# Product of u and the value weights taken unit by unit, and weight units prepared further ahead, in a hybrid attention layer

## The chip, the cores and the metric

One Trainium2 chip, all 8 cores, one program per core. The metric is the device time in microseconds of the slowest core, over whole executions. TensorE (PE) multiplies, with its weight loads in a row of their own (PEld), VectorE (DVE) and ScalarE (ACT) work on elements, GpSimd (POOL) and SyncE (SP) issue transfers.

## The reference, cut to what matters

One layer is run over a prompt of 512 frames and a stream of 32. The change lies in the second token mixer (gated linear attention, GLA), where its output is normed per head, gated and merged, and in the output projection and the feed-forward stage (FF) behind it.

```python
def _mix_projections(h, w_in, ...):
    qa, ka, va, qb, kb, vb, rb, a1, ga, gb = jnp.split(h @ w_in, SPLIT_POINTS, axis=-1)
    ...
def _gla(q, k, v, log_a, s0):
    ...
    att = jnp.einsum('bnthd,bnshd->bnhts', q_in, k_in) * causal
    o_intra = jnp.einsum('bnhts,bnshv->bnthv', att, vb)
    ...
    o = o_intra + jnp.moveaxis(o_inter, 0, 1)
    ...
def _merge(x, oa, ob, rb, ga, gb, g_ob, w_out):
    ob = _rmsnorm(ob, g_ob).reshape(B, T, D_MODEL) * jax.nn.silu(rb)
    m = jax.nn.sigmoid(ga) * oa + jax.nn.sigmoid(gb) * ob
    return x + m @ w_out
def _ffn(x, g, w_gate, w_up, w_down):
    h = _rmsnorm(x, g)
    return x + (jax.nn.silu(h @ w_gate) * (h @ w_up)) @ w_down
```

Widths: model 1024, 4 GLA heads with values of 256, FF width 2816.

## The kernel before

Each core owns 64 prompt rows and 4 stream rows (ROWS = 68) and computes the keys and values that its rows need itself. All weights come from memory in **units** of 128 x 1024 f32 (512 KB), in one fixed order: U_VB is the first of the 8 value units of GLA, U_OUT the first of 8 output units, U_FF the first of 66 FF units. Below, "V unit 7" is U_VB + 7, "output unit 3" is U_OUT + 3, "FF unit 6" is U_FF + 6.

Precision is kept by splitting: ScalarE copies a unit to its high part (`high_parts`, L773), VectorE subtracts that from the raw unit to get the low part, in place of the raw one (`low_parts`, L1036), and TensorE's `three` (L426 to L428) does high x high, high x low and low x high. Each of the three engines walks the units in order. `high_parts(end)` and `low_parts(end)` do all units up to `end` that aren't done yet, at the point of the program where they are called; so the calls, written by hand between the other steps, fix how far ahead each engine works and what its small steps stand behind. A raw slot is free for SyncE's next load, and a high slot for ScalarE's next copy, when TensorE has counted the unit in `unit_done` (RAW_AFTER, HI_AFTER). The high part of V unit 7 needs V unit 0 done, those of output units 0 and 1 have places of their own, and those of output units 2, 3, 4 need V units 1, 2, 3 done.

The stretch at issue runs as follows. For the values the product is turned round: u = (attention weights x rows of x), 8 pieces d of 128 rows for all four heads (xa_hi, xa_lo), and then o = u x V weights, with the product of the state and the decayed query (L650) added at each head's end. This is the product of u. TensorE takes it in two passes n (heads 0 and 1, heads 2 and 3), each in one bank of PSUM (MAIN[n], banks 3 and 0), a head in either half: all 8 k of one head, then all 8 of the other, with the four units of the pass. It counts the units in the second head.

Behind a pass come: the norm on ScalarE (`inverse_norms`, L957, then L783 and L784), the refinement and the merge on VectorE (`merge`, L1046 to L1049, L1301, L1305), four transposes on TensorE (`m_turn`, L657: the turn of m), the turned m's high part on ScalarE (`turned_high`, L964) and its low part on VectorE (`turned_low`, L1310). The output projection (`OUT_ORDER`) takes two units on the first turn before it asks for the second. `second_half` (L1333, L1335) adds x and makes h2 for each half, which is turned (L685) and split in the same way. Between the turns TensorE does transposes and products for the new state (L669, L740). The FF stage takes pairs of units: gate and up ("gu") of a block of 256 columns, first halves (gu 0, gu 1) and then second halves (gu 0, gu 1), where the fourth pair is FF units 6 and 7; then "turn" (L710) and "down", which adds into banks 3 and 0 in turn, three matmuls to each.

The order of VectorE's calls, before:

```python
low_parts(U_OUT)
...
merge(0)
low_parts(U_OUT + 2)
turned_low(0, OA_BANK[0], mthi_ok, mt_ok)
low_parts(U_OUT + 3)
merge(1)
low_parts(U_OUT + 4)
turned_low(1, OA_BANK[1], mthi_ok, mt_ok)
low_parts(U_OUT + 8)
...
second_half(0)
low_parts(U_FF + 2)
turned_low(0, 6, h2hi_ok, h2t_ok)
```

Of the kernel before, what the change touches and what calls it, by code (L numbers as in the profile page):

```python
# [32 lines left out]
KC = D // P  # L33
# [9 lines left out]
HEADS_B, DK, DV = 4, 128, 256  # L43
# [6 lines left out]
ROWS = OWN + OWN_S  # L50
# [18 lines left out]
U_A1, U_KB, U_WV, U_QB, U_KV, U_QA, U_GA, U_RB, U_GB, U_VB, U_OUT, U_FF = 0, 1, 5, 6, 10, 14, 22, 30, 38, 46, 54, 62  # L69
# [97 lines left out]
def layer_program(nc, x_tok, x_t, w_a1, w_units, w_a2, cols, rows, gffn, sections, consts, cache_kt, cache_v, state,  # L167
                  state_half, y, new_k, new_v, new_state_p, new_state_s):
    with ExitStack() as ctx:
# [28 lines left out]
        th = sb("th", [P, 2, T])  # L198
# [9 lines left out]
        st0, sth = sb("st0", [P, HEADS_B, DV]), sb("sth", [P, P])  # L208
# [3 lines left out]
        ps = ctx.enter_context(nc.psum_tensor("ps", [P, 8, 512], F32))  # L212
# [24 lines left out]
        u_hi, u_lo = h3(xa_hi), h3(xa_lo)  # L237
# [55 lines left out]
        MAIN = (3, 0)  # L293
        U_BANK = (4, 5, 6, 7)
        OA_BANK = (2, 1)
        FF_BANK, MT_BANK = (4, 1, 2), (5, 6)


# [55 lines left out]
        def unit(u, nk):  # L354

            return [t.rearrange("p (k c) -> p k c", k=nk) for t in (high_part(u), low_part(u))]
# [66 lines left out]
        def _(pe):  # L423
            def three(out, left, right, first, last):

                pe.matmul(out, left[0], right[0], start=first, stop=False)  # L426
                pe.matmul(out, left[0], right[1], start=False, stop=False)  # L427
                return pe.matmul(out, left[1], right[0], start=False, stop=last)  # L428
# [4 lines left out]
            def part(w, *at):  # L433
                return w[0][(slice(None), *at)], w[1][(slice(None), *at)]
# [55 lines left out]
            for j in range(NT):  # L490
                n = NTOK[j]
# [88 lines left out]
            for j in range(1, NT):  # L580
                n = NTOK[j]
# [51 lines left out]

            for n in range(2):
                pe.wait_ge(gate_ok, 5 + n)
                ws = [unit(U_VB + 4 * n + i, 2) for i in range(4)]
                for hh in range(2):
                    h = 2 * n + hh
                    out = ps[0:ROWS, MAIN[n], hh * DV:(hh + 1) * DV]
                    for k in range(KC):  # L640
                        if hh == 0:
                            if k % 2 == 0:
                                pe.wait_ge(lo_ready, U_VB + 4 * n + k // 2 + 1)
                            if n == 0:
                                pe.wait_ge(u_ok, k + 1)
                        l = (u_hi[:, k, h * ROWS:(h + 1) * ROWS], u_lo[:, k, h * ROWS:(h + 1) * ROWS])
                        mm = three(out, l, part(ws[k // 2], k % 2, slice(hh * DV, (hh + 1) * DV)), k == 0, False)
                        if hh == 1 and k % 2:
                            mm.then_inc(unit_done, 1)
                    mm = pe.matmul(out, qS0[:, h, :], st0[:, h, :], start=False, stop=True)  # L650
                mm.then_inc(o_done, 1)


# [4 lines left out]
                                      ident[0:ROWS, 0:ROWS])  # L658
                mm.then_inc(mt_done, 1)

            pe.wait_ge(on_ok, 1)
            pe.wait_ge(os_ok, 1)
            m_turn(0)

            pe.wait_ge(st_k, 1)
# [85 lines left out]
        def _(act):  # L751
# [8 lines left out]
            def high_parts(end):  # L760

                for u in range(at[0], end):
                    s = RAW_SLOT[u]
                    act.wait_ge(unit_in[s], 16 * RAW_SLOT[0:u + 1].count(s))
                    if u == U_OUT:
                        act.wait_ge(u_done, KC)
                    if HI_AFTER[u] > 0:
                        act.wait_ge(unit_done, HI_AFTER[u])
                    if u == U_A1:
                        act.activation(stack, raw_a1.unsqueeze(2).broadcast_to([P, KC, 5, RANK]), ACT.Copy)\  # L770
                            .then_inc(hi_ready, 1)
                    else:
                        act.activation(high_part(u), raw_part(u), ACT.Copy).then_inc(hi_ready, 1)  # L773
                at[0] = max(at[0], end)
# [173 lines left out]
                    high_parts(U_VB + d)  # L948
            def inverse_norms(n):

                high_parts(U_VB + 8 + 2 * n)
                act.wait_ge(o_done, n + 1)
                if n == 0:
                    act.wait_ge(gate_ok, 6)
                for hh in range(2):
                    h = 2 * n + hh
                    ins = act.activation(th[0:ROWS, n, hh * DV:(hh + 1) * DV], ps[0:ROWS, MAIN[n], hh * DV:(hh + 1) * DV],  # L957
                                         ACT.Square, accum_out=sso[:, h:h + 1])
                link(ins)
                inverse_root(ro[:, 2 * n:2 * n + 2], sso[:, 2 * n:2 * n + 2], 1.0 / DV, or_ok)  # L960
# [4 lines left out]
                    .then_inc(ok, 1)  # L965

            inverse_norms(0)
            high_parts(U_OUT + 3)
            turned_high(0, OA_BANK[0], mt_done, mthi_ok)
            inverse_norms(1)  # L970
            high_parts(U_OUT + 5)
            for i, (b, t, ts) in enumerate(((4, v_tok, vs_tok), (6, k_tok, ks_tok))):
                act.wait_ge(stt_done, i + 1)
                act.activation(t[:, 0:512], ps[:, b, :], ACT.Copy)
# [1 line left out]
                act.activation(ts, ps[0:DEC, b + 1, P:2 * P], ACT.Copy).then_inc(stt_ok, 1)  # L976
            turned_high(1, OA_BANK[1], mt_done, mthi_ok)

            high_parts(U_FF + 3)
            turned_high(0, 6, h2t_done, h2hi_ok)  # L980
            high_parts(U_FF + 6)
            turned_high(1, 7, h2t_done, h2hi_ok)
            act.wait_ge(x2_ok, 2)
            link(act.activation(g_swa, x2, ACT.Square, accum_out=ss2))
            inverse_root(r2, ss2, 1.0 / D, x2r_ok)
            act.preload_act_table_set(EXP_TANH)
            high_parts(U_FF + 8)
            act.wait_ge(r2_ok, 1)

            def gate_tanh(i):  # L990
# [28 lines left out]
        def _(dve):  # L1019
# [273 lines left out]
            def merge(n):  # L1293
                dve.wait_ge(or_ok, n + 1)
                two = slice(2 * n, 2 * n + 2)
                link(refine(sso[:, two], 1.0 / DV, ro[:, two], to[:, two]))
                if n == 0:
                    dve.wait_ge(gate_ok, 6)
                for h in range(2 * n, 2 * n + 2):
                    c = slice(h * DV, (h + 1) * DV)  # L1300
                    ins = dve.scalar_tensor_tensor(out=m_[:, c], in0=ps[0:ROWS, MAIN[n], (h % 2) * DV:(h % 2 + 1) * DV],  # L1301
                                                   scalar=ro[:, h:h + 1], in1=g_gla[:, c], op0=ALU.mult, op1=ALU.mult)
                link(ins)
                c = slice(n * 512, (n + 1) * 512)
                dve.tensor_tensor(m_[:, c], m_[:, c], g_swa[:, c], ALU.add).then_inc(m_ok, 1)  # L1305
# [3 lines left out]
                dve.wait_ge(hi_ok, n + 1)  # L1309
                dve.tensor_tensor(at4(tT_lo), ps[:, bank, 0:4 * ROWS], at4(tT_hi).bitcast(F32), ALU.subtract).then_inc(ok, 1)  # L1310

            low_parts(U_OUT)
            dve.wait_ge(oa_in, 16 * 9)
            dve.wait_ge(on_ok, 1)
            of_pair = g_swa.rearrange("p (a e d) -> p a e d", e=2, d=HD)
# [2 lines left out]
                                         in1=by_pair(o[0:ROWS, :]), op0=ALU.add, op1=ALU.mult).then_inc(oa_ok, 1)  # L1318
            dve.wait_ge(oa_ok, 2)
            merge(0)  # L1320
            low_parts(U_OUT + 2)
            turned_low(0, OA_BANK[0], mthi_ok, mt_ok)
            low_parts(U_OUT + 3)
            merge(1)
            low_parts(U_OUT + 4)
            turned_low(1, OA_BANK[1], mthi_ok, mt_ok)
            low_parts(U_OUT + 8)
            dve.wait_ge(own_in, 16)
# [1 line left out]
            def second_half(n):  # L1330
# [4 lines left out]
                dve.tensor_tensor(h2[:, c], x2[:, c], g_ffn[:, c], ALU.mult).then_inc(h2_ok, 1)  # L1335

            second_half(0)
            low_parts(U_FF + 2)
            turned_low(0, 6, h2hi_ok, h2t_ok)
            second_half(1)  # L1340
            low_parts(U_FF + 4)
            turned_low(1, 7, h2hi_ok, h2t_ok)

            dve.wait_ge(st_done, 1)
# [1 line left out]
            dve.wait_ge(st_done, 2)  # L1346
            dve.scalar_tensor_tensor(out=th[:, 1, 0:P], in0=sth[:, :], scalar=eS, in1=ps[:, 5, P:2 * P], op0=ALU.mult,
                                     op1=ALU.add).then_inc(st_ok, 1)
            low_parts(U_FF + 6)
            dve.wait_ge(x2r_ok, 1)  # L1350
            link(refine(ss2, 1.0 / D, r2, t2))
            dve.tensor_scalar(r2half, r2, 0.5, None, ALU.mult)
# [180 lines left out]
```

## Time and profile before

| | before |
|---|---|
| time, median of 3 runs | 284.2 us (283.58 to 312.66) |
| time of the profiled execution | 283.81 us |
| its span on the slowest core | 282.0 us |
| TensorE, VectorE, ScalarE busy | 259.2, 233.4, 205.5 us |
| weight loads of TensorE busy | 186.8 us |
| spans of the 8 cores | 280.1 to 282.0 us |

Times within the profile count from the span's start. A share of busy time is an average over stages; for one stage the windows are the view, and for one wait the timeline: start, duration, engine, line, operation, output <- input, and in brackets the idle time of the engine ahead of it with what ended it. A matmul's duration contains its drain, so that of two that follow each other the distance of the starts counts. A row "x2" merges two instructions.

### The profile page before, as it was taken

To read this page: it belongs to the slowest core of one execution; us is meant where nothing else is said; L and a number is where in the kernel's file an instruction comes from. 1 tells how busy PE (TensorE), PEld (TensorE's weight loads), DVE (VectorE), ACT (ScalarE), POOL (GpSimd) and SP (SyncE) were. 2 spreads that over 40 slices of the span, in tenths; PEclk is the share of its full clock that TensorE was granted. 3 is DMA by queue.
4 is the path that set the end of the run, shared out by engine and by line. 5 is a ranking of instruction groups with operands and counts; after the bars stand their busy time and mean duration, and the time that the engine had idled before them with its cause. 6 is when DMAs were issued, how large, how long until landed. Compare 5 with 4: busy or idle time off the path is not lost.

```text
span 282.0 us, 4079 instructions; the slowest of 8 cores (280.1 to 282.0 us)
## 1 busy us (share of the span) xinstructions
PE 259.2 (92%) x1470; PEld 186.8 (66%) x1470; DVE 233.4 (83%) x355; ACT 205.5 (73%) x331; POOL 11.7 (4%) x25
## 2 busy tenths in 40 slices
PE   0389998999999899989999999999999999999994
PEld 0389998767556578556988995655566566666652
DVE  2567637899999969999927579999999999999992
ACT  1758559989898895999426469678777977787950
POOL 0004000000000100000105000010000000000000
PEclk9999999999999999999999999999999999999999
DMA  6999998756797993599970799999999999999901
GB/s 126 321 344 321 322 341 256 237 154 188 202 292 209 317 324 132 146 314 334 350 220 5 192 304 328 338 341 341 335 324 327 327 334 329 352 322 320 332 22 42
DMA packets 21244, 75.15 MB, mean 266 GB/s; under 512 B 2878, under 2 KB 3168, under 8 KB 21096
## 3 DMA queue, kind: packets, MB, share of 16 engines
q1 hardware_dynamic: 20080, 71.90, 80.1%
q0 software_dynamic: 1120, 2.97, 3.4%
q8 instruction: 12, 0.20, 0.3%
q14 instruction: 8, 0.07, 0.1%
q10 hardware_dynamic: 24, 0.02, 0.0%
HBM read 74.18 MB, written 0.55 MB: 265 GB/s over the span
## 4 chain that ended last, share of the span: by engine, by line
PE 52%; DVE 25%; DMA 10%; ACT 7%; SPq 4%; issue 2%; DVEq 0%; ACTq 0%
PE ps L426 17%; PE ps L427 15%; PE ps L428 15%; DVE w_lo L1036 11%; DMA w_raw<-w_units 10%; SPq L373 2%; ACT work L912 1%; DVE work L1229 1%; ACT th L834 1%; ACT th L829 1%; ACT th L828 1%; ACT big L826 1%; DVE xa_lo L1036 1%; DVE kp_lo L1036 1%; DVE qAT_lo L1036 1%
## 5 line engine op out<-in xcount | busy, mean ns | idle before, releaser
L1036 DVE TENSOR_TENSOR w_lo<-w_raw,w_hi 128x1024 fp32r<-128x1024 f32 x66 | 77.9, 1217 | 11.6 <-ACT w_hi L773 7.4
L773 ACT ACTIVATE w_hi<-w_raw 128x1024 fp32r<-128x1024 f32 x66 | 66.5, 1049 | 8.3 <-DMA w_raw<-w_units 5.6
L426 PE MATMUL ps<-w_hi,xa_hi 128*68 128x512 f32 (+2 forms) x120 | 44.7, 372 | 4.4 <-DVE w_lo L1036 3.1
L428 PE MATMUL ps<-w_hi,xa_lo 128*68 128x512 f32 (+2 forms) x120 | 43.5, 362 | 0.0
L426 PE MATMUL ps<-w_hi,glaq_r 128*68 128x512 f32 x96 | 38.1, 397 | 1.4 <-DVE glaq_r L1359 0.7
L428 PE MATMUL ps<-w_hi,glaq_r 128*68 128x512 f32 x96 | 37.7, 393 | 0.0
L427 PE MATMUL ps<-w_lo,xa_hi 128*68 128x512 f32 (+2 forms) x92 | 33.9, 368 | 0.0
L427 PE MATMUL ps<-w_lo,glaq_r 128*68 128x512 f32 x70 | 27.6, 394 | 0.0
L426 PEld LDWEIGHTS ps<-w_hi,xa_hi 128*68 128x68 f32 (+1 forms) x120 | 17.2, 143 | 14.1 <-DVE w_lo L1036 4.9
L428 PEld LDWEIGHTS ps<-w_hi,xa_lo 128*68 128x68 f32 (+1 forms) x120 | 17.1, 143 | 7.5
L426 PEld LDWEIGHTS ps<-w_hi,glaq_r 128*68 128x68 f32 x96 | 13.2, 138 | 10.6 <-issue 1.6
L428 PEld LDWEIGHTS ps<-w_hi,glaq_r 128*68 128x68 f32 x96 | 13.2, 138 | 8.9
L427 PEld LDWEIGHTS ps<-w_lo,xa_hi 128*68 128x68 f32 (+1 forms) x92 | 13.0, 141 | 5.6
L458 PE MATMUL ps<-xa_hi,w_hi 128*80 128x272 f32 x8 | 3.5, 439 | 11.4 <-DVE w_hi L1033 11.4
L427 PEld LDWEIGHTS ps<-w_lo,glaq_r 128*68 128x68 f32 x70 | 9.7, 138 | 5.5
L1003 ACT ACTIVATE glaq_r<-ps 128x136 fp32r<-128x136 f32 x11 | 3.1, 283 | 13.9 <-PE ps L710 13.9
L426 PE MATMUL ps<-xa_hi,w_hi 128*128 128x272 f32 x40 | 11.9, 298 | 0.8 <-DVE w_lo L1036 0.7
L1036 DVE TENSOR_TENSOR xk_lo<-xk_raw,w_hi 128x1024 fp32r<-128x1024 f32 x10 | 11.8, 1218 | 0.5 <-ACT w_hi L773 0.5
L427 PE MATMUL ps<-xa_lo,w_hi 128*128 128x272 f32 x40 | 11.7, 292 | 0.0
L426 PE MATMUL ps<-xb_hi,w_hi 128*128 128x272 f32 x40 | 11.7, 292 | 0.0
L428 PE MATMUL ps<-xa_hi,w_lo 128*128 128x272 f32 x40 | 11.6, 290 | 0.0
L428 PE MATMUL ps<-xb_hi,w_lo 128*128 128x272 f32 x40 | 11.6, 289 | 0.0
(328 smaller groups left out, 630.1 us busy)
## 6 DMA issues: line engine op xcount, KB each, us to landing
w_raw<-w_units SPq DMA_DIRECT2D x79, 512.0 KB, 9.4
xk_raw<-w_units SPq DMA_DIRECT2D x13, 512.0 KB, 10.4
xb_raw<-w_units SPq DMA_DIRECT2D x8, 512.0 KB, 10.4
xa_raw<-w_units SPq DMA_DIRECT2D x8, 512.0 KB, 10.5
qAT<-w_units SPq DMA_DIRECT2D x7, 512.0 KB, 9.6
kv<-w_units SPq DMA_DIRECT2D x6, 512.0 KB, 12.3
xk_raw<-x_tok SPq DMA_DIRECT2D x2, 1024.0 KB, 16.8
xa_raw<-x_t SPq DMA_DIRECT2D x2, 544.0 KB, 7.2
```

The costliest lines, as they stand in the source:

```text
L373: sp.dma_start(raw_part(u), w_a1 if u == U_A1 else w_units[u - 1]).then_inc(unit_in[RAW_SLOT[u]], 16)
L426: pe.matmul(out, left[0], right[0], start=first, stop=False)
L427: pe.matmul(out, left[0], right[1], start=False, stop=False)
L428: return pe.matmul(out, left[1], right[0], start=False, stop=last)
L458: mm = pe.matmul(ps[0:STACK, a, 0:TH], w, x, start=k == 0 and i == 0, stop=k == KC - 1 and i == 1)
L773: act.activation(high_part(u), raw_part(u), ACT.Copy).then_inc(hi_ready, 1)
L826: act.activation(halves(la[:, h, :]), ps[:, 0:2, 0:TH], ACT.Relu, scale=-1.0, bias=neg_b_a[:, h:h + 1])\
L828: link(act.activation(halves(th[:, 0, :]), ps[:, 0:2, 0:TH], ACT.Abs, bias=b_a(h)))
L829: ins = act.activation(th[:, 0, :], th[:, 0, :], ACT.Exp, scale=-1.0)
L834: act.activation(th[:, 1, :], th[:, 0, :], ACT.Ln, bias=one[:, :]).then_inc(z_ln, 1)
L1003: act.activation(mid_hi[:, i % 2, :, :].rearrange("p c n -> p (c n)"), ps[:, MT_BANK[i % 2], 0:2 * ROWS], ACT.Copy).then_inc(midhi_ok, 1)
L1036: dve.tensor_tensor(low_part(u), raw_part(u), high_part(u).bitcast(F32), ALU.subtract)\
```

## The change

In each pass the loop over k is now the outer one: at each k three matmuls for the pass's first head and three for the second, each head in a bank of its own (O_BANK: 3 and 2, then 0 and 1). A unit is counted when both heads have used it; the two state products come at the end of the pass. Banks 2 and 1 held the output of the attention (OA_BANK), so the waits for its readers (on_ok, os_ok) move ahead of the product. ScalarE's and VectorE's calls from there to the FF stage ask for one or two units more at each point.

```diff
+        O_BANK = ((3, 2), (0, 1))
...
             for n in range(2):
                 pe.wait_ge(gate_ok, 5 + n)
-                ws = [unit(U_VB + 4 * n + i, 2) for i in range(4)]
+                if n == 0:
+                    pe.wait_ge(on_ok, 1)
+                    pe.wait_ge(os_ok, 1)
+                for k in range(KC):
+                    if k % 2 == 0:
+                        pe.wait_ge(lo_ready, U_VB + 4 * n + k // 2 + 1)
+                    if n == 0:
+                        pe.wait_ge(u_ok, k + 1)
+                    w = unit(U_VB + 4 * n + k // 2, 2)
+                    for hh in range(2):
+                        h = 2 * n + hh
+                        l = (u_hi[:, k, h * ROWS:(h + 1) * ROWS], u_lo[:, k, h * ROWS:(h + 1) * ROWS])
+                        mm = three(ps[0:ROWS, O_BANK[n][hh], 0:DV], l, part(w, k % 2, slice(hh * DV, (hh + 1) * DV)),
+                                   k == 0, False)
+                    if k % 2:
+                        mm.then_inc(unit_done, 1)
                 for hh in range(2):
                     h = 2 * n + hh
-                    out = ps[0:ROWS, MAIN[n], hh * DV:(hh + 1) * DV]
-                    for k in range(KC):
...
-                        if hh == 1 and k % 2:
-                            mm.then_inc(unit_done, 1)
-                    mm = pe.matmul(out, qS0[:, h, :], st0[:, h, :], start=False, stop=True)
+                    mm = pe.matmul(ps[0:ROWS, O_BANK[n][hh], 0:DV], qS0[:, h, :], st0[:, h, :], start=False, stop=True)
                 mm.then_inc(o_done, 1)
...
-            pe.wait_ge(on_ok, 1)
-            pe.wait_ge(os_ok, 1)
             m_turn(0)
...
-                high_parts(U_VB + 8 + 2 * n)
+                high_parts(U_VB + 10 + 2 * n)
                 act.wait_ge(o_done, n + 1)
...
             inverse_norms(0)
-            high_parts(U_OUT + 3)
+            high_parts(U_OUT + 5)
             turned_high(0, OA_BANK[0], mt_done, mthi_ok)
             inverse_norms(1)
-            high_parts(U_OUT + 5)
+            high_parts(U_OUT + 6)
...
-            high_parts(U_FF + 3)
+            high_parts(U_FF + 4)
             turned_high(0, 6, h2t_done, h2hi_ok)
-            high_parts(U_FF + 6)
+            high_parts(U_FF + 7)
...
-            high_parts(U_FF + 8)
+            high_parts(U_FF + 9)
...
-            low_parts(U_OUT)
+            low_parts(U_OUT + 1)
...
             merge(0)
-            low_parts(U_OUT + 2)
+            low_parts(U_OUT + 3)
             turned_low(0, OA_BANK[0], mthi_ok, mt_ok)
-            low_parts(U_OUT + 3)
+            low_parts(U_OUT + 5)
             merge(1)
-            low_parts(U_OUT + 4)
+            low_parts(U_OUT + 6)
             turned_low(1, OA_BANK[1], mthi_ok, mt_ok)
...
             second_half(0)
-            low_parts(U_FF + 2)
+            low_parts(U_FF + 3)
             turned_low(0, 6, h2hi_ok, h2t_ok)
             second_half(1)
-            low_parts(U_FF + 4)
+            low_parts(U_FF + 5)
             turned_low(1, 7, h2hi_ok, h2t_ok)
...
-            low_parts(U_FF + 6)
+            low_parts(U_FF + 7)
```

The readers of o (the norm's square on ScalarE, the merge on VectorE) take it from O_BANK.

## Rows read from the trace of the kernel before

**Rows 1.** The page: busy time, share and instructions of each engine.
```profile
PE 259.2 (92%) x1470; PEld 186.8 (66%) x1470; DVE 233.4 (83%) x355; ACT 205.5 (73%) x331; POOL 11.7 (4%) x25
```
**Rows 2.** Windows: length, engines' busy times (instructions), granted clock, DMA share, GB/s.
```profile
154.60:161.00 6.40, 6.40 (x53) 6.17 (x53) 3.35 (x4) 2.50 (x3) 0.00 (x0) 1.00 0.67 176
...
198.63:279.00 80.37, 79.22 (x356) 47.60 (x356) 73.53 (x86) 57.36 (x73) 0.00 (x0) 1.00 0.87 286
```
**Rows 3.** Timeline of TensorE behind the product: its starts at three waits.
```profile
171.78 0.40 PE L428 MATMUL ps<-xb_hi,glaq_r 128*68 128x512 f32 x1
172.48 0.47 PE L657 MATMUL ps<-cst,big 68*128 68x68 f32 x4 [0.30 <-DVE big L1305]
...
183.04 0.45 PE L426 MATMUL ps<-w_hi,glaq_r 128*68 128x512 f32 x1
...
191.50 0.40 PE L428 MATMUL ps<-w_hi,glaq_r 128*68 128x512 f32 x1
192.20 0.42 PE L426 MATMUL ps<-w_hi,glaq_r 128*68 128x512 f32 x1 [0.30 <-DVE xa_lo L1036]
...
197.89 0.40 PE L428 MATMUL ps<-w_hi,glaq_r 128*68 128x512 f32 x1
198.63 0.42 PE L426 MATMUL ps<-w_hi,glaq_r 128*68 128x512 f32 x1 [0.35 <-DVE w_lo L1036]
...
199.12 0.39 PE L428 MATMUL ps<-w_hi,glaq_r 128*68 128x512 f32 x1
199.35 0.39 PE L426 MATMUL ps<-w_hi,glaq_r 128*68 128x512 f32 x1
```
**Rows 4.** Timeline of VectorE, 160 to 200 us.
```profile
160.00 1.23 DVE L1036 TENSOR_TENSOR w_lo<-w_raw,w_hi 128x1024 fp32r<-128x1024 f32 x1 [2.59 <-ACT w_hi L773]
...
168.57 0.44 DVE L1310 TENSOR_TENSOR glaq_r<-ps,glaq_r 128x272 fp32r<-128x272 f32 x1 [1.03 <-ACT glaq_r L964]
168.93 1.21 DVE L1036 TENSOR_TENSOR w_lo<-w_raw,w_hi 128x1024 fp32r<-128x1024 f32 x1
170.06 0.16 DVE L1046 TENSOR_SCALAR sm<-sm 68x2 f32<-68x2 f32 x1
...
178.62 0.69 DVE L1333 TENSOR_TENSOR big<-ps,big 68x512 f32<-68x512 f32 x1
...
179.95 1.21 DVE L1036 TENSOR_TENSOR xb_lo<-xb_raw,w_hi 128x1024 fp32r<-128x1024 f32 x1
...
182.22 0.43 DVE L1310 TENSOR_TENSOR glaq_r<-ps,glaq_r 128x272 fp32r<-128x272 f32 x1
...
190.83 1.23 DVE L1036 TENSOR_TENSOR xa_lo<-xa_raw,w_hi 128x1024 fp32r<-128x1024 f32 x1
...
197.28 2.35 DVE L1036 TENSOR_TENSOR w_lo<-w_raw,w_hi 128x1024 fp32r<-128x1024 f32 x2
```
**Rows 5.** Timeline of TensorE in the product of u, start and first head's end.
```profile
154.61 0.34 PE L426 MATMUL ps<-w_hi,xa_hi 128*68 128x256 f32 x1
154.78 0.28 PE L427 MATMUL ps<-glaq_r,xa_hi 128*68 128x256 f32 x1
...
157.39 0.28 PE L428 MATMUL ps<-w_hi,xa_lo 128*68 128x256 f32 x1
157.51 0.59 PE L650 MATMUL ps<-st,glaq 128*68 128x256 f32 x2
157.75 0.47 PE L426 MATMUL ps<-w_hi,xa_hi 128*68 128x256 f32 x1
158.05 0.28 PE L427 MATMUL ps<-glaq_r,xa_hi 128*68 128x256 f32 x1
```
**Rows 6.** Timeline of ScalarE around the product of u.
```profile
137.38 1.26 ACT L942 ACTIVATE big<-ps,sm 32x64 f32<-32x64 f32 x4 [2.06 <-PE ps L618]
...
158.90 1.06 ACT L773 ACTIVATE w_hi<-w_raw 128x1024 fp32r<-128x1024 f32 x1 [2.75 <-PE ps L428]
...
169.62 0.20 ACT L784 ACTIVATE sm<-sm 68x2 f32<-68x2 f32 x1
```

More of the change, by code:

```diff
@@ L635, in _ @@
                 pe.wait_ge(gate_ok, 5 + n)
-                ws = [unit(U_VB + 4 * n + i, 2) for i in range(4)]
+                if n == 0:
[14 more added lines that the diff above has]
+                        mm.then_inc(unit_done, 1)
                 for hh in range(2):
                     h = 2 * n + hh
-                    out = ps[0:ROWS, MAIN[n], hh * DV:(hh + 1) * DV]
-                    for k in range(KC):
[L641 to L647, printed above, removed]
-                        if hh == 1 and k % 2:
-                            mm.then_inc(unit_done, 1)
-                    mm = pe.matmul(out, qS0[:, h, :], st0[:, h, :], start=False, stop=True)
+                    mm = pe.matmul(ps[0:ROWS, O_BANK[n][hh], 0:DV], qS0[:, h, :], st0[:, h, :], start=False, stop=True)
                 mm.then_inc(o_done, 1)
@@ L956, in inverse_norms @@
                     h = 2 * n + hh
-                    ins = act.activation(th[0:ROWS, n, hh * DV:(hh + 1) * DV], ps[0:ROWS, MAIN[n], hh * DV:(hh + 1) * DV],
+                    ins = act.activation(th[0:ROWS, n, hh * DV:(hh + 1) * DV], ps[0:ROWS, O_BANK[n][hh], 0:DV],
                                          ACT.Square, accum_out=sso[:, h:h + 1])
@@ L1300, in merge @@
                     c = slice(h * DV, (h + 1) * DV)
-                    ins = dve.scalar_tensor_tensor(out=m_[:, c], in0=ps[0:ROWS, MAIN[n], (h % 2) * DV:(h % 2 + 1) * DV],
+                    ins = dve.scalar_tensor_tensor(out=m_[:, c], in0=ps[0:ROWS, O_BANK[n][h % 2], 0:DV],
                                                    scalar=ro[:, h:h + 1], in1=g_gla[:, c], op0=ALU.mult, op1=ALU.mult)
```

## The prediction

> **What bounds the kernel now.** I read the page first, then windows by stage, then the timelines of the three engines in the stretch that the change touches. The page gives TensorE 92% of the span, VectorE 83%, ScalarE 73% [rows 1], but these are averages over stages. The windows show a dense TensorE where the change works: the product of u is busy throughout at the full clock (granted 1.00, the 2.4 GHz level), and its weight loads fill 6.17 of 6.40 us [rows 2]. So nothing can be gained there but time in which TensorE stands still or changes over.
>
> In TensorE's timeline the reader is to see three places behind it where it waits for VectorE [rows 3]. A matmul of 512 columns is followed by the next after 0.23 us (199.12 to 199.35). The second turn of m could so have started 0.24 after 171.78, at 172.02; it starts at 172.48: 0.46 lost. The fourth pair of FF units could have gone on at 191.73 and does at 192.20: 0.47. The first "down" could have started at 198.12 and does at 198.63: 0.5. At the last two the wait is for a low part that ends just before: 190.83 + 1.23, and the first of two from 197.28, + 1.22 [rows 4]. VectorE's timeline shows why: from the low part at 168.57 to there it works off one queue in program order, low parts of weight units mixed with the small steps on which TensorE waits, with nearly no gap. After 198.63 TensorE is the bound, busy for 79.22 of 80.37 us [rows 2]. Whatever makes VectorE meet the three earlier is worth at most 1.4 us.
>
> **Part 1, both heads at once.** The number of matmuls stays. One of 256 columns is followed by the next after 0.12 us (157.39 to 157.51). The state product at a head's end takes 0.24 (157.51 to 157.75), and the first matmul after it holds the next back to 158.05, 0.30 instead of 0.12: 0.18 for changing over [rows 5]. Now this is paid after each of four heads, then after each pair: 2 x 0.18 = 0.36 us saved, all of it on TensorE's path, as there is no gap to hide it. The first turn of m and its low part on VectorE (168.57 [rows 4]) follow from the product's end and move up by as much, to 168.21.
>
> The new cost is a change of PSUM bank after every three matmuls, 32 blocks where there were 4. The nearest rows are the "down" steps, which change bank in the same way: 199.12 to 199.35 crosses from one bank to the other and is 0.23 like the steps inside a bank [rows 3]. Against it, the entry into the product, which changes bank, shape and operands together, shows 0.17 (154.61 to 154.78) instead of 0.12 [rows 5]. So a change costs 0 to 0.05 us, 28 more of them 0 to 1.4. I take 0, since "down" is the same pattern. A gain is excluded, as the weight loads set the step.
>
> The Trainium skill (TensorE: Matmul & The Clock Gate, A second HAM failure mode: psum-queue depth-cycling) says that a stream which cycles through PSUM banks can idle so often between its groups that the clock swings between its two levels. The trace disagrees for the pattern nearest by: the stretch with all the later "down" steps has a granted clock of 1.00 [rows 2]. By that rule the product would run at the 1.2 GHz level, which is a rival below.
>
> The waits for on_ok and os_ok move ahead of the product. The later of the two follows four ScalarE copies that start at 137.38 and take 1.26 [rows 6], 16 us before the product, so they cost nothing; without that cover the whole product would stand behind them.
>
> **Part 2, units freed earlier.** A weight unit of V is now finished after 12 matmuls, at about 156.1, and not in the second head. ScalarE waited for the first of these until 158.90 [rows 6], 0.38 after the start of the matmul that signals; the twelfth now starts at 155.97, so ScalarE starts at some 156.35, 2.5 us sooner. The high parts of V unit 7 and output units 0 and 1 (about 0.95 each) are then done by 159.3, before the first norms ask for ScalarE at about 161.2. VectorE, idle for 2.59 us before 160.00 [rows 4], does V unit 7 and output unit 0 by 159.8. That is one unit of lead, 1.13 us (168.93 to 170.06 [rows 4]), for nothing. SyncE's loads wait for the same signals and start earlier; the timelines show no engine waiting for a load in this stretch, so I cost that at nothing.
>
> **Part 3, where the units are put on VectorE.** This term decides. Between the low part of the first turn and the second merge stood one unit, output unit 2 (168.93 to 170.06). Now two stand there, output units 3 and 4; ahead of that low part there are two as before (1 and 2 in place of 0 and 1). VectorE is idle for 1.03 us before that low part [rows 4] and stays idle there, as the program's order keeps the units behind it. So the lead isn't spent in the gap, but ahead of a step for which TensorE waits. ScalarE ends the second norms with 169.62 + 0.20 = 169.82 [rows 6], 0.24 before the merge starts, so it hides nothing more. The merge starts at 170.06 + 1.13 - 0.36 = 170.83, and from its start to the turn it takes 172.48 - 170.06 = 2.42 [rows 3, 4]. The turn starts at 173.25: **0.77 later**, after a wait of 1.6 us.
>
> The output product then runs as before, 0.77 later. VectorE has a unit less to do before the first half of x2 and waits some 2 us for TensorE there; that half starts at 178.62 + 0.77 = 179.39. Its two steps take 1.33 (178.62 to 179.95). Then come three low parts instead of two, 3.41 us, and only then the low part of the first turn of h2, at 184.13 instead of 182.22 [rows 4]. It takes 0.44, and TensorE follows some 0.1 behind it: 184.65. Now the FF stage starts at 183.04 [rows 3], held by the state products and not by that low part, which had 183.04 - 182.66 = 0.38 to spare. So the FF stage starts **1.61 later**, 0.84 of it a new wait.
>
> **Part 4, what the lead gives back.** From 184.13 on VectorE has one low part fewer to do. Its list from that step to the end of FF unit 10 took 182.22 to 198.50 = 16.28 [rows 4]. Less 1.13 for the unit, less 0.5 of idle that goes, plus some 0.25 of waiting for the second turn of h2 and 0.5 for the first tanh, both delayed by TensorE, it takes 15.4: end at 199.5. FF unit 6 is ready at about 191.5 and TensorE asks for it at 191.73 + 1.61 = 193.34: the wait of 0.47 is gone. The first "down" starts at 199.6 instead of 198.63: **0.97 later**; unit 10 again ends last there, by about 0.35. After it both engines follow the same program as before with the same lead, and TensorE, idle for 1.15 of the 80.37 us left, can't take it up [rows 2].
>
> **Sum.** The profiled execution took 283.81 us, 1.8 outside its span of 282.0; the median of the three runs is 0.4 above it. 283.81 + 0.97 = **284.8 us**, slightly slower, far inside the 2% that a measurement of this kernel can tell from no change.
>
> **Rivals.** (a) The lead pays: the second merge isn't held up, because something else than the low parts ends last ahead of it. Then the product's 0.36 and all three waits (0.46 + 0.47 + 0.5) go: 283.81 - 1.8 = 282.0. Half of it, the turn late but the FF entry in time, is 0.77 - 0.97 = -0.2: 283.6. For it speaks that VectorE does enter a unit ahead and that all three waits are for VectorE; against it, that both added units stand directly ahead of steps with 0.24 and 0.38 us to spare. (b) Slower by changes of bank: each costs 0.05, or the 0.12 of a whole step if nothing overlaps there, which 28 times is 1.4 to 3.4 on a stretch without a gap: 286.2 to 288.2. It decides from 0.03 a change on (0.9 us in all). (c) The clock falls to its lower level in the product: its 12.9 us (154.61 to 167.5) would double, 297.7, the only case beyond 2%. Against it stands the granted clock of 1.00 [rows 2]. (d) The change doesn't do what it says: ScalarE gets V unit 7 no earlier (its raw slot or another signal holds it), there is no lead, and the added units are pure delay. Then the 1.13 of part 4 isn't given back: 285.9.
>
> **How the numbers follow.** Forecast 0.60 (284.3 to 285.3), (a) 0.22 (282.0 to 283.8), (b) 0.09, (c) 0.03, (d) 0.06. The range goes from 282.6 to 286.4: the forecast, most of (a), (d) and the lower end of (b), some 8 in 10. Faster by over 2% (under 278.5) is in no case, 0.01 for what I haven't thought of; slower by over 2% is (c) with a little of that: 0.04; within 2% 0.95.
>
> **What would show it.** Right: a product 0.3 to 0.4 shorter with steps of 0.12; ScalarE's V unit 7 near 156.4; two low parts between the first turn's low part and the second merge; a wait of about 1.6 us before the second turn of m; three low parts ahead of the low part of h2, and a new wait of about 0.8 before the first FF unit; no wait in the fourth pair of FF units; a wait of some 0.4 before the first "down". Wrong: steps over 0.13 in the product; a merge that starts near 170; a granted clock under 1.00 in the product; or an FF entry without a wait, in which case the kernel is faster and I have misjudged VectorE's order.

## The result and the profile after

The changed kernel takes 285.09 us (median of 9 runs, 284.47 to 285.82), the kernel before 283.65 over its 9: ratio 1.0053, interval 1.0039 to 1.0066. It is slower by half a per cent, within 2%; forecast were 284.8 us and a range of 282.6 to 286.4. The profiled execution took 285.42 us, 283.5 of them its span. Each ratio and its interval leave out the runs in which some cores were granted a lower clock, while the medians are over all runs, so that a ratio is not the quotient of the two medians beside it; where a kernel had hardly any run at full clock, it is said below.

The page after answers to [rows 1]; busy times and counts are nearly what they were.

```profile
PE 259.1 (91%) x1470; PEld 187.1 (66%) x1470; DVE 233.4 (82%) x355; ACT 205.9 (73%) x331; POOL 11.6 (4%) x25
```

The same two windows of the kernel after (columns as in [rows 2]), the product of u and the FF stage. In the product TensorE is busy throughout at 1.00 as before, though it now changes bank every three matmuls; ScalarE and VectorE do more beside it, 5 and 7 instructions for 3 and 4. The stage behind is as dense as before.

```profile
154.60:161.00 6.40, 6.40 (x53) 6.12 (x53) 5.92 (x7) 4.39 (x5) 0.00 (x0) 1.00 0.57 170
...
198.63:279.00 80.37, 79.30 (x357) 47.64 (x356) 74.19 (x86) 58.99 (x74) 0.00 (x0) 1.00 0.86 286
```

TensorE's timeline after: the product, then the places of [rows 3]. Two things are to be seen. In the product the step is 0.12 across a bank too (155.16 to 155.28), and the 48 matmuls of a pass take 5.71 us (154.87 to 160.58) where 24 took 2.90 [rows 5]. But two state products in a row (the line x4) and the matmul behind them fill 0.98 us, 160.58 to 161.56, where before one of each filled 0.54, 157.51 to 158.05 [rows 5]. And behind it the wait of 0.30 before the second turn of m is now 1.43; the first FF unit waits 0.77, where it waited for nothing; the fourth pair of FF units goes on without a wait; the first "down" waits 0.36 as before.

```profile
154.87 0.34 PE L427 MATMUL ps<-w_hi,xa_hi 128*68 128x256 f32 x1
...
155.16 0.28 PE L429 MATMUL ps<-w_hi,xa_lo 128*68 128x256 f32 x1
155.28 0.28 PE L427 MATMUL ps<-w_hi,xa_hi 128*68 128x256 f32 x1
...
160.58 1.03 PE L655 MATMUL ps<-st,glaq 128*68 128x256 f32 x4
161.25 0.47 PE L427 MATMUL ps<-w_hi,xa_hi 128*68 128x256 f32 x1
161.56 0.28 PE L428 MATMUL ps<-w_lo,xa_hi 128*68 128x256 f32 x1
...
167.91 0.41 PE L662 MATMUL ps<-cst,big 68*128 68x68 f32 x4
...
173.83 0.46 PE L662 MATMUL ps<-cst,big 68*128 68x68 f32 x4 [1.43 <-DVE big L1308]
...
185.22 0.45 PE L427 MATMUL ps<-w_hi,glaq_r 128*68 128x512 f32 x1 [0.77 <-DVE glaq_r L1313]
...
193.59 0.40 PE L429 MATMUL ps<-w_hi,glaq_r 128*68 128x512 f32 x1
193.82 0.39 PE L427 MATMUL ps<-w_hi,glaq_r 128*68 128x512 f32 x1
...
200.11 0.42 PE L427 MATMUL ps<-w_hi,glaq_r 128*68 128x512 f32 x1 [0.36 <-DVE w_lo L1039]
```

VectorE's timeline after says why, against [rows 4]: two low parts (169.15, 170.28) between the first turn's low part and the second merge (171.42), and three (181.33 to 183.60) ahead of the low part of h2 at 184.74. Ahead of the first merge (163.14) it now stands idle for 1.88 us; before, this was 0.48:

```profile
162.90 0.17 DVE L1046 TENSOR_SCALAR sm<-sm 68x2 f32<-68x2 f32 x1 [0.48 <-ACT sm L784]
```

And after:

```profile
163.14 0.17 DVE L1049 TENSOR_SCALAR sm<-sm 68x2 f32<-68x2 f32 x1 [1.88 <-ACT sm L787]
...
168.79 0.44 DVE L1313 TENSOR_TENSOR glaq_r<-ps,glaq_r 128x272 fp32r<-128x272 f32 x1 [1.01 <-ACT glaq_r L967]
169.15 1.22 DVE L1039 TENSOR_TENSOR kv_lo<-kv,w_hi 128x1024 fp32r<-128x1024 f32 x1
170.28 1.22 DVE L1039 TENSOR_TENSOR big_lo<-big,w_hi 128x1024 fp32r<-128x1024 f32 x1
171.42 0.16 DVE L1049 TENSOR_SCALAR sm<-sm 68x2 f32<-68x2 f32 x1
...
180.00 0.69 DVE L1336 TENSOR_TENSOR big<-ps,big 68x512 f32<-68x512 f32 x1 [1.93 <-PE ps L429]
...
181.33 1.22 DVE L1039 TENSOR_TENSOR xb_lo<-xb_raw,w_hi 128x1024 fp32r<-128x1024 f32 x1
182.47 1.22 DVE L1039 TENSOR_TENSOR xb_lo<-xb_raw,xa_hi 128x1024 fp32r<-128x1024 f32 x1
183.60 1.21 DVE L1039 TENSOR_TENSOR qAT_lo<-qAT,xa_hi 128x1024 fp32r<-128x1024 f32 x1
184.74 0.43 DVE L1313 TENSOR_TENSOR glaq_r<-ps,glaq_r 128x272 fp32r<-128x272 f32 x1
```

ScalarE after, two rows against [rows 6]: V unit 7 starts at 156.60, not 158.90, and the second norms still end (169.84 + 0.20) well ahead of the merge.

```profile
156.60 1.06 ACT L776 ACTIVATE w_hi<-w_raw 128x1024 fp32r<-128x1024 f32 x1 [0.18 <-PE ps L429]
...
169.84 0.20 ACT L787 ACTIVATE sm<-sm 68x2 f32<-68x2 f32 x1
```

The cores and the runs don't reach the product at the same moment (153.15 to 154.87 us in the profiled execution after, 152.57 to 154.61 before). So every stage below is counted **from the product's first matmul on the same core**; up to the first "down" the cores of a run agree within 0.1 us, and only at the end do some fall behind. Each start is a row of one core's TensorE timeline less the first row; the last column has the earliest and the latest of the eight cores. A dash marks a lower clock.

| kernel | 2nd turn of m | first FF unit | first "down" | end of the span |
|---|---|---|---|---|
| before | 17.87 | 28.43 | 44.02 | 127.34 to 127.54 |
| after | 18.96 | 30.35 | 45.24 | 128.61 to 128.87 |
| e1: product alone | 17.83 | 28.38 | 43.97 | 127.32 to 128.24 |
| e2: calls alone | 19.01 | – | – | – |
| e8: calls alone, again | 19.01 | 30.38 | 45.30 | 128.66 to 128.80 |
| e3: merge place mended | 17.82 | 29.22 | 44.12 | 127.49 to 128.26 |
| e9: FF place mended | 18.96 | 29.52 | 44.43 | 127.79 to 127.89 |
| e10: after, again | 18.96 | 30.32 | 45.24 | 128.56 to 128.85 |
| e5: both mended | 17.82 | 28.38 | 43.29 | 126.64 to 127.61 |
| e11: both, again | 17.83 | 28.38 | 43.29 | 126.65 to 126.79 |
| e6: gap used too | 17.62 | 28.18 | 43.09 | 126.47 to 128.45 |
| e12: three gaps | 17.62 | 28.18 | 42.78 | 126.18 to 127.92 |

After is 1.22 us late at the first "down" and still 1.27 late at the end (128.61 less 127.34): what is lost in front is carried through the FF stage.

### The profile page after: what moved, and what is told of

It reads as the page before. It is cut to its first block, busy times and chain, and to the rows that moved or that the text cites. A ratio compares the mean times of both kernels' runs of the same rounds, so it can differ in the third digit from the quotient of the medians.

```text
span 283.5 us, 4079 instructions; the slowest of 8 cores (281.8 to 283.5 us)
## 1 busy us (share of the span) xinstructions
PE 259.1 (91%) x1470; PEld 187.1 (66%) x1470; DVE 233.4 (82%) x355; ACT 205.9 (73%) x331; POOL 11.6 (4%) x25
## 4 chain that ended last, share of the span: by engine, by line
PE 52%; DVE 25%; DMA 9%; ACT 7%; SPq 4%; issue 2%; DVEq 0%; ACTq 0%
PE ps L427 17%; PE ps L429 15%; PE ps L428 15%; DVE w_lo L1039 10%; DMA w_raw<-w_units 9%; SPq L374 2%; DVE qAT_lo L1039 1%; ACT work L915 1%; DVE work L1232 1%; ACT th L837 1%; ACT th L832 1%; ACT th L831 1%; ACT big L829 1%; DVE xb_lo L1039 1%; DVE kp_lo L1039 1%
```

## The experiments

Times of one group stand against the kernel before on the same chip.

**The product and the calls, apart (e1, e2, e8).** e1 takes the product of the changed kernel and puts all calls of ScalarE and VectorE back (thirteen that the change moves on). e2 is the opposite: the product and its banks as before, the calls as changed.

```
-            low_parts(U_OUT + 3)
+            low_parts(U_OUT + 2)
             turned_low(0, OA_BANK[0], mthi_ok, mt_ok)
-            low_parts(U_OUT + 5)
+            low_parts(U_OUT + 3)
             merge(1)
...
```

That was e1, off the changed kernel and cut to the calls at the second merge. The core of e2, also off the changed kernel:

```
-                        mm = three(ps[0:ROWS, O_BANK[n][hh], 0:DV], l, part(w, k % 2, slice(hh * DV, (hh + 1) * DV)),
-                                   k == 0, False)
+                        mm = three(out, l, part(ws[k // 2], k % 2, slice(hh * DV, (hh + 1) * DV)), k == 0, False)
+                        if hh == 1 and k % 2:
+                            mm.then_inc(unit_done, 1)
...
```

> The product of u as changed (both heads at once, two banks, the two waits ahead of it), all calls of ScalarE and VectorE as before. Times are counted from the product's first matmul; the kernel before has the second turn of m at 17.87 us, the first FF unit at 28.43, the first down at 44.02, the changed kernel 18.96, 30.35, 45.24. Theory (the calls' places on VectorE are the whole loss, the product gains or loses nothing): 17.8, 28.4 and 44.0, ratio to the kernel before 1.000 (0.999 to 1.001). Rival (the new product itself costs something that its own steps don't show, such as later readers of o): at least a third of the loss stays, ratio 1.002 or more.

> The product of u as before (a head after the other, units counted in the second head), all calls of ScalarE and VectorE as changed. Theory now (units counted earlier only fill time in which VectorE would have stood still anyway, since the first merge has 2 us to spare): as the changed kernel, 19.0, 30.4 and 45.3 us from the product's start, ratio to the kernel before 1.0045 (1.003 to 1.006). Rival (the prediction's part 2 and its case d: the early count is what gives VectorE its unit of lead, without it 1.13 us isn't given back): 46.3 us for the first down, ratio 1.0085.

e1 took 284.77 us against 284.98, ratio 1.0014 (0.9988 to 1.0040). Its three starts are those of before, 0.04 to 0.05 earlier; the interval alone would also allow the rival's 1.002, so it is the starts that decide. Five cores end as before too (127.32 to 127.40), the other three later (127.67 to 128.24): on these ScalarE waits 1.7 to 3.4 us for loads behind 197 us, on the five 0.8 at most. TensorE's timeline of e1 has the three old waits, two here:

```profile
153.85 0.34 PE L427 MATMUL ps<-w_hi,xa_hi 128*68 128x256 f32 x1
...
171.68 0.47 PE L662 MATMUL ps<-cst,big 68*128 68x68 f32 x4 [0.30 <-DVE big L1308]
...
197.83 0.43 PE L427 MATMUL ps<-w_hi,glaq_r 128*68 128x512 f32 x1 [0.35 <-DVE w_lo L1039]
```

So the banks cost nothing, the product saves 0.05 and not 0.36, and with the old calls nothing of a lead remains. e2 took 297.63, ratio 1.0439, but with another clock: these windows of its slowest core show 1.00 in the product and 0.81 behind it; in the profiled execution all eight cores have come down to 0.81 by about 180 us.

```profile
154.00:170.00 16.00, 16.00 (x131) 15.07 (x130) 11.96 (x19) 10.24 (x21) 0.00 (x0) 1.00 0.81 234
185.00:200.00 15.00, 14.95 (x64) 9.24 (x64) 13.01 (x24) 9.83 (x16) 1.15 (x2) 0.81 1.01 320
```

Only its turn of m can be read. The same kernel was run again on another chip, as e8:

> The product as before with the changed calls, once more, as the first profile had a granted clock of 0.81 from about 180 us on, on all cores. Theory (the early count only fills time in which VectorE stood still): 19.0, 30.4 and 45.3 us from the product's start for the second turn of m, the first FF unit and the first down, ratio to the kernel before 1.0045. Rival (without the early count 1.13 us isn't given back): first down at 46.3, ratio 1.0085.

e8 took 284.81 us against 283.68, ratio 1.0033 (1.0017 to 1.0049), at a clock of 1.00. TensorE's timeline of e8:

```profile
153.34 0.34 PE L426 MATMUL ps<-w_hi,xa_hi 128*68 128x256 f32 x1
...
172.36 0.47 PE L657 MATMUL ps<-cst,big 68*128 68x68 f32 x4 [1.44 <-DVE big L1305]
...
183.72 0.45 PE L426 MATMUL ps<-w_hi,glaq_r 128*68 128x512 f32 x1 [0.73 <-DVE glaq_r L1310]
```

The calls alone make the whole loss, and the lead with it: 45.30 at the first "down", beside 45.24 for the whole change. The lead doesn't come from units that are freed earlier. VectorE's timeline of e8, same core, shows where the extra unit goes:

```profile
158.73 1.23 DVE L1036 TENSOR_TENSOR w_lo<-w_raw,w_hi 128x1024 fp32r<-128x1024 f32 x1 [2.59 <-ACT w_hi L773]
159.87 1.22 DVE L1036 TENSOR_TENSOR w_lo<-w_raw,xb_hi 128x1024 fp32r<-128x1024 f32 x1
...
162.33 0.17 DVE L1046 TENSOR_SCALAR sm<-sm 68x2 f32<-68x2 f32 x1
...
167.31 0.44 DVE L1310 TENSOR_TENSOR glaq_r<-ps,glaq_r 128x272 fp32r<-128x272 f32 x1 [0.34 <-ACT glaq_r L964]
```

V unit 7 comes as late as before, behind the same idle 2.59 us. The unit behind it takes the idle time ahead of the first merge (0.48 before, none here) and, as that merge starts later, most of the idle time ahead of the first turn's low part (1.03 before, 0.34 here). That low part itself starts 13.97 us behind the product's start, and 13.96 before [rows 4, 5].

**The two places (e3, e4, e9, e10).** The changed kernel with VectorE's calls a unit back at one place each. e3 puts one of the two units ahead of the second merge behind it:

```
-            low_parts(U_OUT + 5)
+            low_parts(U_OUT + 4)
             merge(1)
             low_parts(U_OUT + 6)
```

e4, and e9 again, take one low part more before VectorE waits for x2's first half, so that two and not three stand ahead of the low part of h2:

```
-            low_parts(U_OUT + 8)
+            low_parts(U_FF + 1)
             dve.wait_ge(own_in, 16)
```

> The changed kernel with one call of VectorE put back: one unit, not two, between the low part of the first turn of m and the second merge. Theory (two places, each holds up the FF stage by itself, and only the later of what they leave counts): second turn of m back at 17.85 us from the product's start, first FF unit at 29.3 as three low parts still stand ahead of the low part of h2, first down at 44.25; ratio 1.001. Rival (the merge's place is the whole loss, what comes behind only passes it on): FF unit at 28.4, first down at 43.1, ratio 0.9965. Rival (the two places add up, half each): ratio 1.0022.

> The changed kernel with FF unit 0 done by VectorE ahead of the first half of x2, where it stands still for 1.93 us, so that two low parts and not three stand between that half and the low part of h2. Theory: second turn of m stays at 18.96 us from the product's start, first FF unit at 29.5 without a wait for VectorE, no wait in the fourth pair, first down at 44.2; ratio 1.001. Rival (the FF place is the whole loss): first down at 43.1 to 43.4, ratio 0.997. Rival (the places add up): ratio 1.0022.

e3 took 285.16 us against 284.98, ratio 1.0009 (0.9984 to 1.0035). The turn of m is back at 17.82, and the FF stage waits 0.76 as in the changed kernel. TensorE's timeline of e3:

```profile
153.19 0.34 PE L427 MATMUL ps<-w_hi,xa_hi 128*68 128x256 f32 x1
...
171.01 0.46 PE L662 MATMUL ps<-cst,big 68*128 68x68 f32 x4 [0.30 <-DVE big L1308]
...
182.41 0.45 PE L427 MATMUL ps<-w_hi,glaq_r 128*68 128x512 f32 x1 [0.76 <-DVE glaq_r L1313]
```

e4 settles nothing: 297.21 us, with the same lower clock as e2 on that chip; one of its six runs was at full clock, 285.94. It was run again as e9, and the changed kernel as e10 beside it.

> The changed kernel with FF unit 0 ahead of the first half of x2, once more for the same reason. Theory: 18.96, 29.5 and 44.2 us, ratio 1.001. Rival (the FF place is the whole loss): first down at 43.1 to 43.4, ratio 0.997. Rival (the two places add up): first down at 44.7, ratio 1.0022.

> The changed kernel itself, to be read beside the next one on the same chip: 18.96, 30.35 and 45.24 us, ratio to the kernel before 1.0045 to 1.005.

e9 took 283.80 us, ratio 1.0008 (0.9994 to 1.0021), e10 284.89, ratio 1.0044 (1.0023 to 1.0065). In TensorE's timeline of e9 the turn still waits 1.43, and the FF stage follows without a wait:

```profile
153.33 0.34 PE L427 MATMUL ps<-w_hi,xa_hi 128*68 128x256 f32 x1
...
172.29 0.46 PE L662 MATMUL ps<-cst,big 68*128 68x68 f32 x4 [1.43 <-DVE big L1308]
...
182.84 0.45 PE L427 MATMUL ps<-w_hi,glaq_r 128*68 128x512 f32 x1
```

**Both places (e5, e11), and the idle time of VectorE (e6, e12).** e5 makes both edits. e6 makes them and also takes output unit 3 (the call with U_OUT + 4) ahead of the first turn's low part, into VectorE's idle 1.0 us, so that no unit stands between that low part and the second merge. e6 off e5:

```
-            low_parts(U_OUT + 3)
+            low_parts(U_OUT + 4)
             turned_low(0, OA_BANK[0], mthi_ok, mt_ok)
-            low_parts(U_OUT + 4)
             merge(1)
```

e12 does the same at two more places where VectorE is idle: one more FF unit ahead of the second turn's low part of h2, one more ahead of the wait for r2. e12 off e6:

```
-            low_parts(U_FF + 5)
+            low_parts(U_FF + 6)
             turned_low(1, 7, h2hi_ok, h2t_ok)
...
+            low_parts(U_FF + 9)
             dve.wait_ge(r2_ok, 1)
```

> The changed kernel with both places mended: one unit between the low part of the first turn of m and the second merge, and FF unit 0 ahead of the first half of x2. Theory (the lead itself is worth the two later waits, the places in which it was spent cost more than that): second turn of m at 17.85 us from the product's start, first FF unit at 28.4, no wait in the fourth pair of FF units, first down at 43.1; ratio to the kernel before 0.9965 (0.995 to 0.998). Rival (the two waits before were not for VectorE's lead, or TensorE has no more to give there): ratio 1.000, at best the kernel before.

> The changed kernel with output unit 3 put into VectorE's gap ahead of the low part of the first turn, nothing between that low part and the second merge, output units 4 and 5 behind the merge, and FF unit 0 ahead of the first half of x2. Theory: the second turn of m now waits for the norm alone and starts some 0.15 to 0.25 us earlier than in the kernel before, at 17.65 us; first FF unit at 28.2, first down at 42.9; ratio 0.996. Rival (three low parts ahead of the low part of the first turn push that one back by a unit): the output product starts 0.5 or more later and the ratio is 0.998 or above.

e5 took 284.36 us against 284.48, ratio 0.9982 (0.9958 to 1.0007); e6 284.84, ratio 1.0014 (0.9990 to 1.0039). The turn and the first FF unit start as expected, the first "down" 0.19 later (43.29 and 43.09), as its wait of 0.36 stays; but the kernels' times hardly move. In e6's profiled execution some 2 us lie between the ends of the three cores on which ScalarE waits 1.4 us at most for loads behind 197 us (126.47 to 126.55) and the last of the five on which it waits 1.9 to 4.3 (128.45). So e5 was repeated on the chip of e8 to e10, where the ends lie closer together:

> The changed kernel with both places mended, once more. Theory: 17.83, 28.38 and 43.29 us as in its first profile, 0.73 us before the kernel before and 1.95 before the changed one, ratio 0.9975 to the kernel before where loads don't hold up the last units. Rival (what is gained at the first down is lost again to loads near the end): ratio 0.999 to 1.001, with ScalarE waits for loads of a microsecond or more on the slowest core behind 200 us.

e11 took 283.30 us, ratio 0.9983 (0.9966 to 1.0000), with all its cores' ends at 126.65 to 126.79. TensorE's timeline of e11:

```profile
153.50 0.34 PE L427 MATMUL ps<-w_hi,xa_hi 128*68 128x256 f32 x1
...
171.32 0.47 PE L662 MATMUL ps<-cst,big 68*128 68x68 f32 x4 [0.30 <-DVE big L1308]
...
181.88 0.45 PE L427 MATMUL ps<-w_hi,glaq_r 128*68 128x512 f32 x1
...
196.79 0.42 PE L427 MATMUL ps<-w_hi,glaq_r 128*68 128x512 f32 x1 [0.36 <-DVE w_lo L1039]
```

This is the best version found by its time: 0.7 us ahead of before on its cores, 0.17% in the time, at the edge of what can be told.

> As the kernel with units in the gaps (output unit 3 ahead of the low part of the first turn, none between it and the second merge, FF unit 0 ahead of the first half of x2), and two more units into VectorE's last two gaps: FF unit 5 ahead of the low part of the second turn of h2, where it stood still for 0.47 us, FF unit 8 ahead of the first gating, where it stood still for 0.37. Theory (a unit costs nothing where VectorE stands still or the step behind it has slack): second turn of m at 17.62 us from the product's start, first FF unit at 28.18, the wait of 0.36 before the first down is gone, down at 42.6 instead of 43.09; 1.4 us less than the kernel before on a core that loads don't hold up, ratio 0.995 (0.9935 to 0.998). Rival (loads near the end hold up the slowest core): 42.6 all the same, but a ratio of 0.998 to 1.001 and ScalarE waits for loads on the slowest core.

e12's first "down" comes at 42.78, 1.24 ahead of before and without a wait, but it took 284.64 us against 284.45, ratio 1.0025 (0.9993 to 1.0057). Where that went is seen in the spans of two cores and their waits behind 197 us. Core 1 ends 3.2 us after core 6: it reaches the product 1.46 later (154.38 and 152.92) and needs 1.74 more behind it (127.92 and 126.18). There its ScalarE waits for weight units to land, 3.8 us in the two rows below, and TensorE waits 1.7 us at the "down" steps; core 6 has no row of waits for a load, and TensorE's wait is 0.7. The other cores fit: the four that wait 0.5 us or less for loads end at 126.18 to 126.25, the four that wait 2.2 to 4.4 at 126.88 to 127.92. That the one makes the other is read from these rows, not tried, and TensorE's 1.0 us of longer waits is not all of the 1.74. The spans of e12:

```profile
core 1: 282.3 us, clock 1.000
...
core 6: 279.1 us, clock 1.000
```

The waits of e12's core 1 (engine and line, what ended the wait: total us, times, longest):

```profile
ACT w_hi L776 <- DMA w_raw<-w_units: 2.9, 4, 1.2
...
PE ps L427 <- DVE glaq_r L1362: 1.7, 2, 1.0
ACT xb_hi L776 <- DMA w_raw<-w_units: 0.9, 2, 0.5
```

And the row of its core 6:

```profile
PE ps L427 <- DVE glaq_r L1362: 0.7, 1, 0.7
```

**The state products (e7).** The product of the changed kernel with one state product a pass instead of two; the inter-chunk term of the first head of each pass is left out, and that head's sum is closed with its last k instead (a line not shown).

```
-                for hh in range(2):
+                for hh in range(1, 2):
                     h = 2 * n + hh
                     mm = pe.matmul(ps[0:ROWS, O_BANK[n][hh], 0:DV], qS0[:, h, :], st0[:, h, :], start=False, stop=True)
```

> The changed kernel without the state product of the first head of each pass (that part of o is left out). In the changed kernel the four half products of a pass take 0.67 us from their first start to the next pass. Theory (every state product pays its own change-over, so putting two together saves nothing): a pass gets 0.42 to 0.46 us shorter, 5.94 us instead of 6.38. Rival (the prediction's: one change-over of 0.18 for the pair, the product itself 0.24): 0.24 shorter, 6.14.

TensorE's timeline of e7, end of the first pass:

```profile
154.10 0.34 PE L427 MATMUL ps<-w_hi,xa_hi 128*68 128x256 f32 x1
...
159.81 0.59 PE L655 MATMUL ps<-st,glaq 128*68 128x256 f32 x2
160.05 0.47 PE L427 MATMUL ps<-w_hi,xa_hi 128*68 128x256 f32 x1
160.36 0.28 PE L428 MATMUL ps<-w_lo,xa_hi 128*68 128x256 f32 x1
```

The pass takes 160.05 - 154.10 = 5.95 us, with two state products 161.25 - 154.87 = 6.38: the second one costs 0.43, although it stands right behind the first. From the first to the second matmul behind them the same comes out: 160.36 - 159.81 = 0.55 with one, 0.98 with two.

## Why the prediction was right, and where not

**Part 1, one term was wrong.** "2 x 0.18 = 0.36 us saved" took the change-over for something that a row of state products pays once. It isn't: a state product at a head's end costs 0.24 + 0.30 - 0.12 = 0.42 with what follows [rows 5], and two in a row 0.98 - 0.12 = 0.86, 0.43 each; e7 shows it by leaving one out. Measured saving: 0.04 to 0.05 by e1, so the sign "a product 0.3 to 0.4 shorter" did not show. The missing 0.31 is found again in what the change lost beyond the forecast: +1.27 at the end, counted from the product, where +0.97 was forecast. The remaining 0.17 of the 1.44 between the medians wasn't taken apart. That the time itself lies only 0.29 from the 284.8 forecast, while the change was 1.44 for 0.97, is in part chance: the sum started from one execution of 283.81, and the median before is 283.65.

**Banks and clock, right.** 0 for the changes of bank: the step is 0.12 across banks, 48 matmuls take 5.71 us beside 2.90 for 24, e1's starts aren't later, the granted clock stays 1.00. With that rivals (b) and (c) fall. The Trainium skill (TensorE: Matmul & The Clock Gate, A second HAM failure mode: psum-queue depth-cycling), named beside (c), tells of a TensorE that, cycling through the banks, idles briefly between its groups of matmuls, so often that its clock swings. Here it doesn't idle: the window shows it busy 6.40 of 6.40 us. That "the weight loads set the step" isn't shown, and the rows speak against it: with the same 68 weight columns the step is 0.12 for 256 columns and 0.23 for 512 [rows 3, 5], and in the trace of the kernel before two such loads start 0.06 apart (195.28 and 195.34). The columns that stream could set the step as well.

**Part 2, the events right, the reason for the lead wrong.** V unit 7 starts 1.73 us behind the product's start, foretold 156.35 - 154.61 = 1.74. But "that is one unit of lead for nothing" put VectorE's lead down to the early release. e8 has the old product with the new calls and the same start of "down" (45.30 and 45.24), and e1 has the new product with the old calls and no lead (43.97). The lead is made by the order of the calls; VectorE's idle time around the first merge holds the extra unit even when the units are freed late. What the early release adds is idle time ahead of the first merge: 1.88 us in the changed kernel, none in e8. The changed calls leave it unused; whether one more unit there would pay was not tried. Rival (d), which took 1.13 of loss from a late release, had its price wrong for the same reason.

**Part 3, right.** The steps as foretold: two low parts ahead of the second merge, a wait of 1.43 idle before the turn, three low parts ahead of h2, a wait of 0.77. Counted from the product's start, the turn is 1.09 later where 0.77 was forecast, the FF stage 1.92 later where 1.61 was: both 0.31 or 0.32 more, which is Part 1's error. Each place was confirmed alone. With both mended (e11) the first "down" comes at 43.29; with the unit before the merge left (e9) it is 1.14 later, with the one before h2 left (e3) 0.83 later, with both (after) 1.95, nearly the sum of 1.97. So the two delays add, one low part of 1.13 each but for the 0.3 that the second has to spare. The theory in the expectations of e3 and e9, that only the later of the two counts, is wrong in this, though its numbers came close; e9's 44.43 lies between its 44.2 and the 44.7 of the rival that has them add, half each.

**Part 4, right.** The wait in the fourth pair of FF units goes, that before the first "down" stays at 0.36, and of the 1.92 at the FF entry 1.92 - 1.22 = 0.70 is given back, forecast 1.61 - 0.97 = 0.64. At the first "down" that makes 1.22 for 0.97, only 0.25 more. e11 shows nearly the same lead without the two delays: 0.73, of which 0.05 is the product's. Rival (a), "the lead pays", is not what the change did, since the low parts do end last ahead of the merge. Of its 1.8 us e11 gets 0.7: the product's 0.36 isn't there, and the waits before the turn (0.30) and the first "down" (0.36) stay.

**Still open.** Why loads near the end come late for some cores, so that gains in front of the FF stage vanish in the time of the slowest core. The changed calls aren't needed for it: e1 meets it with the old ones (128.24). And one and the same kernel meets it in one profiled execution and not in the other: as e5 its core 0 waits 3.0 us for loads and ends at 127.61, as e11 on another chip no core ends behind 126.79. Whether the higher demand of e6 and e12 adds to it no run separates, and e12 was run on one chip alone.

## What to carry to other kernels

Moving an engine's queue one unit ahead helped here where the unit went into idle time; put directly ahead of a small step on which the bound engine waits, it cost its whole length less the slack of that step, and the two such places added. Look at what stands immediately before each such step, and mend the place, not the lead. And before a saving is claimed for grouping like instructions, look for a row in which two of them already stand together.

## What the runs showed of the hardware

A state product (f32, 256 columns) between f32r matmuls costs 0.42 us [rows 5], and one that follows another 0.43 (e7), where a matmul of f32r with as many columns costs 0.12. A change of bank at every third matmul costs nothing that shows (0.12, e1). In the profiled executions of e2 (298.07 us) and e4 (297.26) all eight cores were granted 0.81 from about 180 us on, while those of e1 and e3 on the same chip showed 1.00, and so did both kernels on another chip (e8, e9). In another execution of e2 (296.88 us) only cores 2 to 5 had the lower mean clock, 0.92, and the others 1.00. What sets it off wasn't found.
